# One operand of the expert products in PSUM, and another order of the first stage's work

## The chip, the cores and the metric

The kernel runs on one core of a Trainium2 chip. The metric is the device time of one execution in microseconds (us), given as the median over several executions.

## What is computed

Two layers of a small decoder act on 512 prompt tokens and on 8 sample tokens (one step each, against a cache of 1024 keys and values). Layer 0 has a gated short convolution and a dilated window attention of 8 heads, layer 1 a causal pooling. Each layer ends in an expert retrieval, which is most of the work: for each token and each of 8 heads, 16 of 16384 experts are picked by product keys, and each expert is one row of 1024 numbers in a table `u` and one in a table `v`.

```python
def retrieve(hb):                                   # hb: normalised tokens
    q = (hb @ wq).reshape(chunk, PEER_HEADS, 2, PEER_HALF)
    s = einsum('nhcd,hckd->nhck', q, subkeys)
    sv, si = top_k(s, 16)
    cs, ci = top_k(sv[:, :, 0, :, None] + sv[:, :, 1, None, :], 16)
    expert = i1 * N_KEYS + i2                       # indices taken back from ci, si
    g = softmax(cs)
    act = gelu(einsum('nd,nhkd->nhk', hb, u_tab[expert]))
    return einsum('nhk,nhkd->nd', g * act, v_tab[expert])
```

All numbers are 32-bit floats.

## The kernel before

**Tiles and tasks.** The prompt is cut into four tiles of 128 tokens, one token to a partition. A task is one head of one tile (8 x 4 of them in a layer), and one more task per layer holds the sample's tokens; it has 8 steps in place of 16. In step `k` of a task GpSimd gathers 128 rows of `u` (512 KB) into one of five slots of `RING` and 128 rows of `v` into one of eight (lines 712 to 740, the gather itself is line 715). It reads the indices from SBUF. VectorE multiplies a landed `u` slot with the normalised rows `Hv[:, i + 1, :]` of the tile and sums along the row (`product`, line 1562). It then frees the slot (`u_freed`), for which the next gather waits. ScalarE makes a diagonal matrix of the gates (line 1174), TensorE multiplies it with the landed `v` slot and accumulates in PSUM banks 6 and 7 (`accumulate`, line 1026), and frees the slot (`v_freed`). The gathers of `u` for one task alternate with those of `v` for the task before.

**The rest of the work** is cut into pieces (`pieces`, line 81). `agenda` spreads them over the steps of the tasks ahead of their use, and each engine runs its part of a piece at a fixed place between its own steps: `between` (line 1613) on VectorE also holds a part of the next task's search for its top 16. Only the first stage, up to the first head's scores, is done before any gather (`opening`, line 188). Pieces that go through PSUM take the banks 0 to 4 in turn (`psum_jobs`, line 303); TensorE opens a bank when the engine that read it last has emptied it. Bank 5 collects the attention's outputs of one tile.

**The first stage.** Attention runs over 16 units `m` (two tiles x eight heads). In a unit TensorE does `attend` (scores of unit m+1, transposes of unit m's probabilities at line 762, their product with the values of unit m-1 at line 811), then a projection chunk (`gated`, 16 matmuls, line 780), and in the first eight units also `qrep`, which spreads a sample's query over the partitions (line 841). VectorE does the mask and maximum of unit m+1 (lines 1346 to 1350), waits for ScalarE's exponential (line 1090), and sums it up in `count` (line 1357, semaphore `probs_ready`, for which TensorE's transposes of that unit wait). VectorE's part of `qrep` (`sample_scored`, lines 1382 and 1385) stands ahead of `count` in its queue. It multiplies a block of cached keys with the query and sums over each head. SyncE loads the blocks (`load_kv`, lines 568 to 571): three loads from the cache and one of the sample's own new row, which a DMA takes from `RING` once the projections have made it. The first two blocks are loaded in the piece `own`, behind waits for `kns` and the four `v` chunks.

**SyncE's queue** issues the loads of the inputs (lines 634 to 644), and then, piece by piece in the same order, the weight chunks (line 549, each three chunks ahead of its use), the key blocks and the stores. GpSimd issues sixteen copies of 2 MB from cache to output in the first stage (line 707), paced by the projection chunks, at most two at a time.

Of the kernel before, what the change touches and what calls it, by code (L numbers as in the profile page):

```python
# [35 lines left out]
B = 8  # L36
# [23 lines left out]
NB = 5  # L60
ACC_BANK = 6
U_SLOTS = 5
V_SLOTS = 8
# [17 lines left out]
def pieces(l, b):  # L81
# [15 lines left out]
    if (l, b) == (0, 0):  # L97
# [13 lines left out]
        for m in range(BT * NH + 1):  # L111
            out.append((("attend", b, m), 0.9))
            out.append((("exp", b, m + 1), 0.9))
            if m < 8:
                out.append((gated[m], 2.8))
                out.append((("qrep", m), 1))
            elif m == 8:
                out.append((("tails", b), 1))
                out.append((("weights",), 1))
            else:  # L120
                if m < 13:
                    out.append((gated[m - 1], 2.8))
                out.append((("so", m - 9), 1))
            out.append((("count", b, m + 1), 0.9))
        out.append((("gathered",), 1))
# [177 lines left out]
def psum_jobs():  # L303
    names = [job for piece in all_pieces() for job in jobs_of(piece)]
    return {name: (i % NB, i // NB) for i, name in enumerate(names)}


def build(nc, x_prompt, x_sample, state_conv, state_win_k, state_win_v, state_pool, norm_mix, w_in_ab,
# [5 lines left out]
    with ctx:  # L314
# [126 lines left out]

        PSUM = ctx.enter_context(nc.psum_tensor("PSUM", [P, 8, 512], f32))


# [88 lines left out]
        def _(sp):  # L533
# [17 lines left out]
            def load_norm(e):  # L551
# [4 lines left out]
                sp.dma_start(G[:], src.to_broadcast([P, D])).then_inc(g_loaded, 16)  # L556

            def load_kv(n):

                b, a = n % B, n % 2  # L560
                cache, own = (state_win_k, k_s) if n < B else (state_win_v, v_s)
                if n >= 2:
# [7 lines left out]
                sp.dma_start(kv[0:64, a, 2, :], cache[0, b, :, :].rearrange("(r s) n -> r s n", s=16)[:, 0, :]).then_inc(kv_loaded[a], 16)  # L570
                sp.dma_start(kv[64:65, a, 2, :], own[b:b + 1, :]).then_inc(kv_loaded[a], 16)

            def front(piece):
# [15 lines left out]
                if kind == "own":  # L589
                    wait_emptied(sp, ("kns",))  # L590
                    for c in range(CA):
                        wait_emptied(sp, ("v", 0, c))
                    sp.wait_ge(kv_cleared, 1)
                    load_kv(0)
                    load_kv(1)
                if kind == "qrep":
# [44 lines left out]
            sp.dma_start(conv_st_rows, state_conv[0].rearrange("b j n -> (b j) n")).then_inc(small_loaded, 16)  # L641
            sp.dma_start(sk_nat0, peer_subkeys[0]).then_inc(sk_loaded, 16)
            for t in range(BT, T):
                sp.dma_start(X[:, t + 1, :], x_prompt[0, t * P:(t + 1) * P, :]).then_inc(x2_loaded, 16)
# [98 lines left out]
        def _(pe):  # L743
            opened = []

            def open_bank(name):
                b, use = JOBS[name]
                assert len(opened) == use * NB + b, name
                opened.append(name)
# [456 lines left out]
        def _(dve):  # L1206
# [381 lines left out]
            def add_unit(tau, at, n=P, bank0=ACC_BANK):  # L1588

                dve.wait_ge(v_freed, V_SLOTS + first(tau))  # L1590
                for half in range(2):
                    row = Xf[0:n, at + half * 512:at + half * 512 + 512]
                    last = V.tensor_tensor(row, PSUM[0:n, bank0 + half, :], row, ALU.add)  # L1593
                last.then_inc(acc_added, 1)
# [29 lines left out]

            def tile_unit(l, i):
                for h in range(PH):
                    tau = task(l, i, h)
                    for k in range(TOP):
                        product(tau, Hv[:, i + 1, :], k)
                        between(tau, k)  # L1630
# [18 lines left out]
            for l in range(L):  # L1649
                for i in range(T):  # L1650
                    tile_unit(l, i)
                tau = sample_task(l)
                dve.wait_ge(hrep_moved, 32 * PH * (l + 1))
                for k in range(PAIRS):
                    product(tau, hrep[:], k)
                    for place in places(tau, k):
                        between(tau, place)
# [50 lines left out]
```

## Time and profile before

| | |
|---|---|
| median of 3 runs | 3272.7 us (3269.93 to 3280.29) |
| the profiled execution | 3284.03 us, of which the span of its instructions is 3282.3 us |
| TensorE, VectorE, GpSimd, ScalarE busy | 82%, 64%, 69%, 22% of the span |
| moved by DMA | 1221.30 MB, mean 372 GB/s |
| first gather of `u` | 323.98 us after the start |
| last gather of `v` | 3263.20 us |

In the views, PE is TensorE's matmuls, PEld its weight loads, DVE VectorE, ACT ScalarE, POOL GpSimd, SP SyncE; L715 is line 715 of the kernel. A row of the timeline gives the start in us, the duration in us, the engine, line and operation, and in brackets the idle time before it with what ended it. The windows view gives for each stretch, and in this order, PE, PEld, DVE, ACT and POOL busy in us with their instructions, the granted clock of TensorE as a share of full speed, the busy share of the 16 DMA engines, and what they moved.

### The profile page before, as it was taken

The page shows a single profiled execution, that of the slowest core. Times are in us where ns is not written, and L with a number is a line of the kernel's source. Part 1 is how long each engine was busy: PE and PEld are TensorE (multiplying, and loading weights), DVE is VectorE, ACT ScalarE, POOL GpSimd, SP SyncE. Part 2 cuts the span into 40 slices and gives each one's busy share as a digit, 9 for nine tenths or more (in the row PEclk, how much of TensorE's full clock was granted, in tenths as well). Part 3 has the DMA queues.
Part 4 walks back from the last instruction along what each step waited for, and adds up shares of the span by engine and source line. Part 5 has one row for each costly group of instructions (what it writes and reads, how often), then busy time and mean ns, then how long its engine had stood idle before and what let it go on. Part 6 is the DMA issues. An engine that isn't in the chain of part 4 may idle for free.

```text
span 3282.3 us, 27359 instructions
## 1 busy us (share of the span) xinstructions
PE 2690.1 (82%) x7627; PEld 1302.9 (40%) x7627; DVE 2110.5 (64%) x5181; ACT 721.2 (22%) x1723; POOL 2256.4 (69%) x2128
## 2 busy tenths in 40 slices
PE   7589789999988887877888888777888977777778
PEld 6357446455544442322344334222344422222222
DVE  3343765778576666766666666667666766676664
ACT  1111122323222212212212122122212222222222
POOL 2000767777777776777777677777777777777776
PEclk9789899999999999999999899999999999999999
DMA  7754999999999999999999999999999999999998
GB/s 276 254 201 153 357 381 407 406 378 366 391 403 409 406 409 394 394 355 371 400 409 409 343 379 394 367 367 371 408 409 408 385 386 409 405 396 382 400 406 342
DMA packets 330965, 1221.30 MB, mean 372 GB/s; under 512 B 37980, under 2 KB 38248, under 8 KB 329913
## 3 DMA queue, kind: packets, MB, share of 16 engines
q0 software_dynamic: 300288, 1124.17, 88.1%
q1 hardware_dynamic: 30529, 95.38, 8.1%
q8 instruction: 65, 1.06, 0.1%
q14 instruction: 83, 0.68, 0.1%
HBM read 1213.68 MB, written 38.37 MB: 381 GB/s over the span
## 4 chain that ended last, share of the span: by engine, by line
POOL 49%; issue 16%; DMA 16%; PE 8%; DVE 3%; ACT 0%; DVEq 0%; POOLq 0%; ACTq 0%
POOL RING L715 49%; DMA RING<-in_peer_v,idx 8%; DMA RING<-in_peer_u,idx 7%; PE PSUM L1026 6%; PE PSUM L780 2%; DVE RING L1562 1%; PE PSUM L762 0%; DMA RING<-in_peer_v,pidx 0%; PE PSUM L791 0%; DVE H L1222 0%; PE PSUM L1016 0%; DVE X L1593 0%; DVE H L1235 0%; PE PSUM L800 0%; ACT L1167 0%
## 5 line engine op out<-in xcount | busy, mean ns | idle before, releaser
L1026 PE MATMUL PSUM<-RING,diag 128*128 128x512 f32 (+1 forms) x4160 | 2020.2, 619 | 497.0 <-DMA RING<-in_peer_v,idx 456.2
L1562 DVE CUSTOM_DVE_ANT_0 RING<-RING,H 128x1024 f32<-128x1024 f32 x1024 | 1253.8, 1225 | 823.0 <-DMA RING<-in_peer_u,idx 818.3
L1026 PEld LDWEIGHTS PSUM<-RING,diag 128*128 128x128 f32 (+1 forms) x4160 | 736.0, 191 | 1669.1 <-DMA RING<-in_peer_v,idx 1001.6
L715 POOL DMA_INDIRECT RING<-in_peer_u,idx x1024 | 1083.8, 1058 | 427.3 <-issue 292.8
L715 POOL DMA_INDIRECT RING<-in_peer_v,idx x1024 | 1114.8, 1089 | 318.9 <-issue 298.1
L1174 ACT ACTIVATE diag<-ident,gate 128x128 f32<-128x128 f32 x1024 | 380.8, 395 | 977.4 <-PE PSUM L1026 976.8
L780 PE MATMUL PSUM<-HT,WCH 128*128 128x264 f32 (+1 forms) x1664 | 404.1, 399 | 11.9 <-DVE YT L1457 5.9
L780 PEld LDWEIGHTS PSUM<-HT,WCH 128*128 128x128 f32 x1664 | 326.1, 199 | 87.7 <-issue 33.2
L1068 ACT ACTIVATE YT<-PSUM 128x264 f32<-128x264 f32 (+2 forms) x68 | 27.2, 400 | 616.4 <-PE PSUM L780 602.2
L707 POOL DMA_DIRECT2D out_win_v_sample<-in_state_win_v x8 | 3.9, 493 | 158.1 <-PE PSUM L780 158.1
L1167 ACT ACT_TABLE_LOAD x73 | 93.7, 1283 | 1.3
L762 PE MATMUL PSUM<-ident,H 128*128 128x128 f32 (+1 forms) x200 | 36.4, 308 | 68.8 <-DVE den L1357 45.5
L1562 DVE DVE_READ_ACCUMULATOR2_ANT dots<- 128x1 f32 x1040 | 85.4, 82 | 0.0
L1160 ACT ACT_TABLE_LOAD x66 | 84.7, 1283 | 1.2
L707 POOL DMA_DIRECT2D out_win_k_sample<-in_state_win_k x8 | 4.2, 527 | 91.6 <-PE PSUM L780 70.4
L762 PEld LDWEIGHTS PSUM<-ident,H 128*128 128x128 f32 (+1 forms) x200 | 25.8, 159 | 94.6 <-DVE den L1357 52.1
L1167 ACT ACTIVATE act_h<-dots 128x8 f32<-128x8 f32 x132 | 27.3, 206 | 160.2 <-DVE dots L1562 159.7
L1090 ACT ACTIVATE H<-H,negm 128x128 f32<-128x128 f32 (+3 forms) x32 | 18.0, 562 | 200.7 <-DVE negm L1350 200.7
L1068 ACT ACTIVATE HT<-PSUM 128x512 f32<-128x512 f32 (+3 forms) x43 | 21.2, 493 | 184.3 <-PE PSUM L762 97.8
L780 PE MATMUL PSUM<-YT,WCH 128*128 128x264 f32 (+1 forms) x256 | 59.1, 389 | 0.6 <-DVE YT L1421 0.6
L1016 PEld LDWEIGHTS PSUM<-SKT,YT 128*128 128x128 f32 (+1 forms) x320 | 41.9, 172 | 33.0 <-issue 28.6
L780 PEld LDWEIGHTS PSUM<-YT,WCH 128*128 128x128 f32 x256 | 49.6, 194 | 11.9 <-issue 4.5
(190 smaller groups left out, 1500.1 us busy)
## 6 DMA issues: line engine op xcount, KB each, us to landing
WCH<-in_peer_wq SPq DMA_DIRECT2D x64, 512.0 KB, 6.8
WCH<-in_w_in_ab SPq DMA_DIRECT2D x48, 512.0 KB, 6.7
RING<-in_peer_u,idx POOLq DMA_INDIRECT x1024, 8.9
RING<-in_peer_v,idx POOLq DMA_INDIRECT x1024, 9.0
out_win_k_sample<-in_state_win_k POOLq DMA_DIRECT2D x8, 2046.0 KB, 10.0
out_win_v_sample<-in_state_win_v POOLq DMA_DIRECT2D x8, 2046.0 KB, 8.7
WCH<-in_w_out_ab SPq DMA_DIRECT2D x16, 512.0 KB, 6.4
RING<-in_state_win_k SPq DMA_DIRECT2D x16, 256.0 KB, 5.7
```

The lines of the kernel that those rows point to most:

```text
L707: pool.dma_start(out[0, b, 0:PAST - 1, :].rearrange("r n -> (r n)").rearrange("(a n) -> a n", a=P), src[0, b, 1:PAST, :].rearrange("r n -> ...
L715: pool.indirect_dma_start(rows[:, use % slots, :], None, table.rearrange("l e d -> (l e) d"), bass.IndirectOffsetOnAxis(ap=at, axis=0),).t ...
L762: last = nc.tensor.transpose(out[0:cols, n * width:n * width + rows], src, ident[0:rows, 0:rows])
L780: last = nc.tensor.matmul(out[:, 0:width], w[:, k, :], rows[:, k, 0:width], start=(k == 0), stop=(k == KD - 1))
L1016: last = nc.tensor.matmul(out[0:m, j * P:(j + 1) * P], qp[:, hc % 2, j * P:j * P + m], SKT[:, hc, :], start=True, stop=True)
L1026: last = nc.tensor.matmul(PSUM[0:out_n, bank0 + half, :], diag[0:n, k % DIAGS, 0:out_n], v_rows[0:n, use % V_SLOTS, half * 512:(half + 1) ...
L1068: emptied(nc.scalar.activation(out, src, ACT.Copy, scale=scale), name)
L1090: nc.scalar.activation(S[:, m % 2, 0:w], S[:, m % 2, 0:w], ACT.Exp, bias=negm[:, m % 2:m % 2 + 1]).then_inc(exp_ready, 1)
L1160: nc.scalar.activation(ex[:, par, :], cs[:, par, :], ACT.Exp, bias=ncs[:, par:par + 1], accum_out=exsum[:, par:par + 1]).then_inc(gates_ex ...
L1167: nc.scalar.activation(act_h[:, tau % SETS, part], dots[:, tau % SETS, part], ACT.Gelu).then_inc(gelu_done, 1)
L1174: nc.scalar.activation(diag[:, k % DIAGS, 0:n], selector, ACT.Copy, scale=gate[:, tau % SETS, k:k + 1]).then_inc(diag_ready, 1)
L1562: V.tensor_tensor_reduce(out=u_rows[:, s, :], in0=u_rows[:, s, :], in1=row, scale=1.0, scalar=0.0, op0=ALU.mult, op1=ALU.add, accum_out=do ...
```

## The change

Three things are changed.

- From the third tile of layer 0 on, and for both sample tasks, the rows of a tile that all its products share are first copied once to PSUM (banks 4 and 5), and the products read them there. The copy waits until the last product before it is done. Bank 4 is taken out of the rotation of the pieces from the piece `hT 3` on (the projection to the expert queries of the second half in layer 0), so that four banks are left to them.
- In the first stage `count` stands ahead of `qrep`, of the sample's weights (`tails`, `weights`) and of `so` in the list of pieces. The projection chunks keep their place ahead of it.
- The cache parts of the first two key blocks are loaded at the start of the program, behind the sub-keys and ahead of the second half of the prompt. In the piece `own` only the sample's two own rows are loaded.

```diff
@@ pieces
             if m < 8:
                 out.append((gated[m], 2.8))
+            elif 8 < m < 13:
+                out.append((gated[m - 1], 2.8))
+            out.append((("count", b, m + 1), 0.9))
+            if m < 8:
                 out.append((("qrep", m), 1))
             elif m == 8:
                 out.append((("tails", b), 1))
                 out.append((("weights",), 1))
             else:
-                if m < 13:
-                    out.append((gated[m - 1], 2.8))
                 out.append((("so", m - 9), 1))
-            out.append((("count", b, m + 1), 0.9))
@@ psum_jobs
     names = [job for piece in all_pieces() for job in jobs_of(piece)]
-    return {name: (i % NB, i // NB) for i, name in enumerate(names)}
+    cut = names.index(("hT", 3, 0, 0))
+    uses, jobs = [0] * NB, {}
+    at = -1
+    for i, name in enumerate(names):
+        at = (at + 1) % (NB if i < cut else NB - 1)
+        jobs[name] = (at, uses[at])
+        uses[at] += 1
+    return jobs
@@ build
+        row = PSUM[:, ROW_BANK:ROW_BANK + 2, :].rearrange("p a n -> p (a n)")
@@ sync engine
+            def load_own(n):
+
+                sp.dma_start(kv[64:65, n % 2, 2, :], (k_s if n < B else v_s)[n % B:n % B + 1, :]).then_inc(kv_loaded[n % 2], 16)
...
-                sp.dma_start(kv[64:65, a, 2, :], own[b:b + 1, :]).then_inc(kv_loaded[a], 16)
+                if n >= 2:
+                    load_own(n)
...
-                    sp.wait_ge(kv_cleared, 1)
-                    load_kv(0)
-                    load_kv(1)
+                    load_own(0)
+                    load_own(1)
...
             sp.dma_start(sk_nat0, peer_subkeys[0]).then_inc(sk_loaded, 16)
+            sp.wait_ge(kv_cleared, 1)
+            load_kv(0)
+            load_kv(1)
             for t in range(BT, T):
@@ vector engine
             def tile_unit(l, i):
+                source = Hv[:, i + 1, :]
+                if l or i >= BT:
+                    wait_emptied(dve, [name for name in JOBS if JOBS[name][0] == ROW_BANK][-1])
+                    dve.wait_ge(u_freed, first(task(l, i, 0)) + U_SLOTS)
+                    step(V.tensor_copy(row, source))
+                    source = row
                 for h in range(PH):
                     tau = task(l, i, h)
                     for k in range(TOP):
-                        product(tau, Hv[:, i + 1, :], k)
+                        product(tau, source, k)
                         between(tau, k)
...
                 dve.wait_ge(hrep_moved, 32 * PH * (l + 1))
+                dve.wait_ge(u_freed, first(tau) + U_SLOTS)
+                step(V.tensor_copy(row, hrep[:]))
                 for k in range(PAIRS):
-                    product(tau, hrep[:], k)
+                    product(tau, row, k)
```

## Rows read from the trace of the kernel before

**Rows 1.** Page, first part: busy time, share of the span and instructions of each engine.

```profile
PE 2690.1 (82%) x7627; PEld 1302.9 (40%) x7627; DVE 2110.5 (64%) x5181; ACT 721.2 (22%) x1723; POOL 2256.4 (69%) x2128
```

**Rows 2.** Groups by line and form: busy us, mean ns, idle us before them, releasers.

```profile
L1562 DVE CUSTOM_DVE_ANT_0 RING<-RING,H 128x1024 f32<-128x1024 f32 x1024 | 1253.8, 1225 | 823.0 <-DMA RING<-in_peer_u,idx 818.3 <-DVE sv L1522 0.2
L715 POOL DMA_INDIRECT RING<-in_peer_v,idx x1024 | 1114.8, 1089 | 318.9 <-issue 298.1 <-PE PSUM L1026 20.7
L715 POOL DMA_INDIRECT RING<-in_peer_u,idx x1024 | 1083.8, 1058 | 427.3 <-issue 292.8 <-DVE dots L1562 88.2 <-DVE idx L1556 46.3
```

**Rows 3.** Waits, whole span: us in total, times, longest us.

```profile
DVE RING L1562 <- DMA RING<-in_peer_u,idx: 818.3, 823, 4.4
...
POOL RING L715 <- issue: 600.0, 1964, 2.0
```

**Rows 4.** Timeline of VectorE and GpSimd, 2237 to 2241 us.

```profile
2237.87 1.29 DVE L1593 TENSOR_TENSOR X<-PSUM,X 128x512 f32<-128x512 f32 x2 [2.54 <-PE PSUM L1026]
2238.06 0.94 POOL L715 DMA_INDIRECT RING<-in_peer_u,idx  x1 [0.30 <-issue]
2239.08 1.22 DVE L1562 CUSTOM_DVE_ANT_0 RING<-RING,H 128x1024 f32<-128x1024 f32 x1
...
2239.31 1.79 POOL L715 DMA_INDIRECT RING<-in_peer_v,idx  x1 [0.30 <-issue]
```

**Rows 5.** Windows of the gather phase: two of 50 us, then 1074 to 3258.

```profile
1000.00:1050.00 50.00, 45.28 (x134) 23.75 (x132) 32.09 (x79) 12.62 (x30) 37.57 (x38) 1.00 1.03 409
1400.00:1450.00 50.00, 36.20 (x76) 13.24 (x74) 33.08 (x79) 9.87 (x23) 39.94 (x34) 0.97 0.95 347
1074.00:1796.00 722.00, 585.59 (x1538) 269.37 (x1537) 481.52 (x1175) 161.17 (x391) 548.08 (x514) 0.99 1.01 394
1796.00:1876.00 80.00, 67.67 (x206) 33.80 (x204) 51.01 (x135) 16.53 (x45) 51.23 (x46) 0.93 0.95 351
1876.00:2548.00 672.00, 545.26 (x1381) 239.24 (x1380) 461.50 (x1120) 150.16 (x360) 522.45 (x484) 0.98 1.00 387
2548.00:3258.00 710.00, 554.22 (x1183) 202.91 (x1181) 468.61 (x1145) 161.73 (x377) 544.92 (x531) 0.99 1.02 397
```

**Rows 6.** Timeline around the first `qrep`: SyncE, VectorE, TensorE.

```profile
84.94 6.04 SPq L568 DMA_DIRECT2D RING<-in_state_win_k  x1
...
104.35 1.75 DVE L1382 TENSOR_TENSOR RING<-RING,PSUM 128x1536 f32<-128x1536 f32 x1 [16.91 <-DMA RING<-RING]
...
108.15 0.47 PE L762 MATMUL PSUM<-ident,H 128*128 128x128 f32 x1 [16.00 <-DVE den L1357]
```

**Rows 7.** Timeline of TensorE: one projection chunk at 120 us, one at 205 us.

```profile
120.12 5.47 PE L780 MATMUL PSUM<-HT,WCH 128*128 128x264 f32 x16
...
205.60 3.78 PE L780 MATMUL PSUM<-HT,WCH 128*128 128x264 f32 x16
```

**Rows 8.** Groups by line from 86 to 186 us, columns as in rows 2.

```profile
L780 PE MATMUL PSUM<-HT,WCH 128*128 128x264 f32 x128 | 42.9, 506 | 0.0
...
L1382 DVE TENSOR_TENSOR RING<-RING,PSUM 128x1536 f32<-128x1536 f32 x8 | 14.0, 1754 | 38.8 <-PE PSUM L841 19.7 <-DMA RING<-RING 16.9 <-issue 2.2
L1385 DVE TENSOR_REDUCE SC<-RING 128x24 f32<-128x1536 f32 x8 | 14.0, 1752 | 0.3
L841 PE MATMUL PSUM<-RING,W 8*128 8x512 f32 x16 | 9.0, 640 | 0.0
...
L762 PE MATMUL PSUM<-ident,H 128*128 128x128 f32 x9 | 4.0, 442 | 42.5 <-DVE den L1357 42.5
```

**Rows 9.** Windows of the first stage, columns as in rows 5.

```profile
86.00:108.00 22.00, 5.37 (x21) 3.62 (x21) 4.56 (x8) 1.42 (x5) 0.49 (x1) 0.66 0.87 274
108.00:186.00 78.00, 53.75 (x162) 37.15 (x162) 33.13 (x64) 5.44 (x20) 2.46 (x5) 0.78 0.65 228
201.00:231.00 30.00, 29.51 (x124) 16.74 (x124) 14.99 (x47) 2.34 (x6) 0.99 (x2) 1.00 0.76 276
```

**Rows 10.** SyncE's timeline at the start: a sub-key load, then the later chunk loads.

```profile
5.18 0.52 SPq L642 DMA_DIRECT2D RING<-in_peer_subkeys  x1
...
26.23 33.92 SPq L549 DMA_DIRECT2D WCH<-in_w_in_ab  x8
```

## What the change will do: the prediction

> **What bounds the kernel now.** I read the busy times first, then the groups by line, the waits, the windows, and last single rows of the timeline. By busy time TensorE leads with 82% and GpSimd has 69% [rows 1], but neither figure says what sets the pace. From 324 us on, everything hangs on the gathers. VectorE stands idle for 818 us until a row of `u` lands [rows 2, 3]. GpSimd hardly ever waits for anybody: its 2048 gathers of the prompt cost 1114.8 + 1083.8 = 2198.6 us busy, and ahead of them stand 600 us of "issue", about 0.30 us each, in which it waits for nothing that the profile shows [rows 2, 3]. Waits for a free slot come to 88.2 + 20.7 = 109 us. So GpSimd, which writes the gathers' descriptors, is nearly always at work.
>
> The windows show the second limit. In one stretch of 50 us the DMA engines move 409 GB/s at a busy share of 1.03, in another 347 GB/s at 0.95 [rows 5]. In the first GpSimd does 38 gathers in 37.6 us, in the second 34 in 39.9 us: 0.99 and 1.17 us for one. An undisturbed gather takes 0.94 us [rows 4], so the pair of gather and issue is done in 0.94 + 0.30 = 1.24 us, which would feed 524 KB / 1.24 us = 423 GB/s, above the 409 that the DMA engines reach. Hence the rule of this kernel: where GpSimd runs undisturbed the DMA engines are the bound at 409 GB/s; where its gathers are stretched, GpSimd is.
>
> What stretches them is in rows 4. A gather that starts 0.2 us into VectorE's `X<-PSUM,X` takes 0.94 us. The next one starts 0.23 us into a product (two operands in SBUF), and takes 1.79 us: the product has 0.99 us left, and the gather ends 0.80 us after it. I went through the timelines for the pattern. 549 gathers start with more than 0.2 us of a prompt product to run, and they last 1.38 us on average; the last row of rows 4 is one. 28 start inside an instruction that reads one of its two operands in PSUM, and all take 0.93 or 0.94 us; the second row of rows 4 is one. The mean of 1.07 us over all gathers [rows 2] is this mixture.
>
> Before the gathers, the first stage is bound by a chain through VectorE. Between 86 and 186 us TensorE waits 42.5 us for `count` [rows 8], because VectorE has the sample's product and sum (1.75 + 1.75 us) ahead of it in its queue. The first of these waits is the longest, 16.0 us: the product waits 16.9 us for the own row's DMA, which is behind key loads on SyncE, one of which takes 6.04 us to issue [rows 6].
>
> **The row in PSUM.** It takes the second SBUF operand from 6 x 128 + 16 = 784 products, all after 1074 us. What the gathers lose there is GpSimd's busy time less 0.941 us a gather, over the three long windows: (548.1 - 514 x 0.941) + (522.5 - 484 x 0.941) + (544.9 - 531 x 0.941) = 64.4 + 67.0 + 45.2 = 177 us [rows 5]. Not all of it can come back, since 409 GB/s is next. At that rate the bytes of these windows take 722 x 394/409 = 695.5, 672 x 387/409 = 635.9 and 710 x 397/409 = 689.2 us, so the gain is 26.5 + 36.1 + 20.8 = 83.4 us. GpSimd's own floor, 1529 x 1.245 = 1904 us, is below these 2021 us, so it doesn't bind. The stretch from 1796 to 1876 us, where the layers meet, would give 80 - 80 x 351/409 = 11.3 us more; I count none of it, since GpSimd is busy for only 51 us of 80 there [rows 5], so that slots and not the gather's length hold it. Other instructions with two SBUF operands (the norms, two steps of the search) go on stretching gathers; where a backlog of transfers stands in the queues this is covered. I take 79 us, with ends of 60 and 95.
>
> What it adds is 8 copies of 128x1024 to PSUM. No row shows such a copy. From below it is a half of a product, 0.6 us, from above twice one, 2.45 us [rows 2]; 1536 elements with a PSUM operand take 1.754 us [rows 8], hence about 1.2 us. Behind it in VectorE's queue stands the tile's first product, behind that the slot and a gather of `u`. Eight times 1.2 to 2.5 us, 10 to 20 us, is hidden by VectorE's idle time of about 0.8 us per product [rows 2] and by the five slots: 0 us, and 20 if nothing covered it. The wait for `u_freed` asks for products that VectorE itself has just run, and the one for bank 4 for jobs that ended four tasks earlier. A product that reads PSUM is not shown. The elementwise rows say it costs the same: 1536 elements take 1.754 us with PSUM and 1.752 us without [rows 8]. If it were 0.1 us longer, 78 us of VectorE's work would lie beside some 600 us of its idle time. Four banks in place of five: the expert queries and their scores are 32 jobs in seven tasks or about 3.5 steps each, and are emptied about one step later, so no wait: 0, and not below it.
>
> The Trainium skill, page "VectorE: DVE Perf Modes", section "The TRN2 errata", gives VectorE a fixed 120 cycles from PSUM and 58 from SBUF. That would be an estimated 65 ns a product or 51 us of VectorE's work in all, under the same cover. The rows here don't agree, with 1.754 beside 1.752 us [rows 8].
>
> **`count` ahead of `qrep`, and the early loads.** TensorE's work in a unit of the first eight is the chunk and the `qrep` matmuls and little else. At the clock of this stretch (0.66 and 0.78 of full speed on average, so partly at 2.4 and partly at 1.2 GHz, with waits in every unit) a chunk takes 5.47 us, and 3.78 us where the clock is full [rows 7, 9]. In the new order `probs_ready` comes before the sample's product, and TensorE goes on. If all waits went and the clock stayed up, the gain would be 42.5 us of waits and 42.9 - 8 x 3.78 = 12.7 us of clock [rows 8, 7]: 55 us. Two things take from it. VectorE still needs 3.5 us of sample work, about 0.9 for mask and maximum, 1.1 to wait for the exponential, and 0.3 to 0.7 for `count` and the convolution's input, some 6.2 us a unit. And the transfers need their time: this stretch moves 22 x 0.274 + 78 x 0.228 = 23.8 MB [rows 9], which at 409 GB/s take 58 us. That leaves 100 - 58 = 42 us, or 50 if the cache copies trail behind. The own rows are now first in SyncE's part, but a first issue may again take 6 us there [rows 6]; meanwhile TensorE has a unit of work. If each key block came late (its wait for the sum before, four issues, landing: about 8.7 us a unit), the gain would be 100 - 70 = 30 us. I take 43 us, with ends of 25 and 55. In the units from `weights` on, TensorE already runs without gaps (29.5 of 30 us [rows 9]): 0 to 2 us, taken as 1.
>
> On SyncE six loads move ahead of the prompt's second half, of the norm and of the chunks. One issue takes 0.52 us there, and the next chunk load isn't due before 26.2 us [rows 10]: 3 us of issue and 1.3 MB (3 us at 409 GB/s) beside it, hidden. At 6.04 us an issue it would be 36 us, of which some 18 would delay the projections; the queue is empty then, so I take 0. The gathers begin as much earlier as the first stage is shorter, and all later work is tied to them, so this gain reaches the end in full.
>
> **Sum.** 79 + 43 + 1 = 123 us. Against the profiled execution: 3284.0 - 123 = 3161 us. The median is 11.3 us lower, 3272.7 - 123 = 3150. The rate of 409 GB/s is a floor for both, so if the profiled run lost its 11 us to stretched gathers, the median has less to gain. I take the middle, 3155 us, a gain of 3.6%.
>
> **The rivals.**
> (a) The row frees nothing, because descriptor writing is held up by something that the product keeps, its output in SBUF for example. Then only the first stage gains: 3272.7 - 44 = 3229 us. Against it stand the 28 gathers beside a PSUM operand; `X<-PSUM,X` writes SBUF too [rows 4]. The Trainium skill, page "SBUF — State Buffer", section "Who interferes with whom", says two things. Two SBUF inputs contend with a GpSimd instruction that reads SBUF, which the trace bears out. It also infers that descriptor generation needs the shared write interface only, so that a plain two-operand instruction wouldn't hold it up; by this the result would be rival (a), and the 1.79 us of rows 4 speak against it. Chance 5%.
> (b) The gathers speed up but the slots now hold GpSimd before 409 GB/s, since a burst of VectorE's other work comes more often on an empty queue. Half the gain: 3272.7 - 40 - 44 = 3189 us. For it: 109 us of slot waits already [rows 2]. Chance 8%.
> (c) The first stage stays bound by key blocks or transfers, with the row as forecast: 3272.7 - 79 - 15 = 3179 us. Chance 7%.
> (d) Slower: reading PSUM beside TensorE's writes slows the product. VectorE is busy (481.5 + 51.0 + 461.5 + 468.6)/784 = 1.87 us per product, of 2184/784 = 2.79 us [rows 5], so 0.92 us are free. It decides from a product of 1.225 + 0.92 + 44/784 = 2.20 us. At twice its present length, 2.45 us, VectorE needs 784 x 3.09 = 2423 us in place of 2184: 3272.7 + 239 - 44 = 3468 us. Against it: 0.65 us for 512 elements beside the same matmul stream [rows 4]. Chance 3%.
> (e) More than forecast, the full 95 and 55 us: 3272.7 - 150 = 3123 us. Chance 4%.
>
> **How the numbers follow.** The forecast has 73%, from 3125 to 3188 us, its terms at 60 to 95 and 25 to 55 us but not all at one end. The range of 3125 to 3194 us takes in (b) and (c) in part and leaves (a), (d), (e) and some tails out, nearly 2 in 10. This kernel's measurement tells 0.3%, 10 us, from no change. All cases but (d) are faster by more: 0.95 faster, 0.02 the same (a weak first stage with (a)), 0.03 slower.
>
> **What would show it.** The first gather near 280 us in place of 324; TensorE's wait for `count` nearly gone and the clock up between 86 and 140 us; the products at about 1.22 us with PSUM as operand; the gathers at a mean near 0.96 us from the third tile on and still above 1.1 in the first two; 405 to 409 GB/s in nearly every window after that, with more slot waits on GpSimd. It is wrong if gathers still stretch beside PSUM products, or if the rate stays under 400 with short gathers.

## The result, and the profile after

| | before | after |
|---|---|---|
| median | 3280.45 us (10 runs, 3269.93 to 3292.89) | 3196.41 us (10 runs, 3192.3 to 3208.76) |
| profiled execution | 3284.03 us | 3192.19 us |
| first gather of `u` | 323.98 us | 292.49 us |

The ratio of the medians is 0.9747, with a 95% interval of 0.9728 to 0.9766: 84 us less. The profiled pair differs by 91.8 us. Forecast were 3155 us, a range of 3125 to 3194. The kernel gained, by both of its parts, but each gave some seven tenths of what I had summed, and the time lies 2 us above the range. The forecast was counted from the 3272.7 us of three runs; over ten runs the median before is 3280.45 us, 7.7 us higher.

The page of the changed kernel, its first part (to rows 1) and two rows of its fifth part, and then its groups by line (to rows 2):

```profile
PE 2672.5 (84%) x7627; PEld 1294.9 (41%) x7627; DVE 2122.2 (67%) x5189; ACT 720.6 (23%) x1723; POOL 2081.3 (65%) x2128
...
L1579 DVE CUSTOM_DVE_ANT_0 RING<-RING,PSUM 128x1024 f32<-128x1024 f32 x784 | 956.5, 1220 | 595.6 <-DMA RING<-in_peer_u,idx 568.5
...
L1579 DVE CUSTOM_DVE_ANT_0 RING<-RING,H 128x1024 f32<-128x1024 f32 x256 | 313.2, 1224 | 185.3 <-DMA RING<-in_peer_u,idx 183.7
```

```profile
L732 POOL DMA_INDIRECT RING<-in_peer_v,idx x1024 | 1023.5, 1000 | 323.3 <-issue 287.2 <-PE PSUM L1043 35.8 <-DVE dots L1579 0.3
L732 POOL DMA_INDIRECT RING<-in_peer_u,idx x1024 | 1001.4, 978 | 531.9 <-DVE dots L1579 283.3 <-issue 202.2 <-DVE idx L1573 46.3
...
```

GpSimd is busy 175 us less, and its wait for a free `u` slot went from 88 to 283 us. A product takes 1.220 us with the row in PSUM and 1.224 us with it in SBUF. The windows (to rows 5) run from the first product of the third tile on, cut where the layers meet. The next fence has one gather group of that stretch, and the six copies of a tile's rows, with minimum, median and maximum in ns:

```profile
1039.00:1739.50 700.50, 581.32 (x1538) 267.41 (x1536) 484.24 (x1177) 161.52 (x393) 486.40 (x513) 0.99 1.02 406
1739.50:1820.00 80.50, 67.25 (x203) 33.37 (x202) 54.30 (x139) 16.69 (x42) 45.32 (x48) 0.93 0.92 347
1820.00:2490.00 670.00, 565.68 (x1458) 251.28 (x1457) 481.88 (x1168) 153.76 (x369) 479.44 (x501) 0.98 1.02 405
2490.00:3160.00 670.00, 520.61 (x1091) 186.33 (x1090) 449.59 (x1095) 156.09 (x363) 482.52 (x507) 0.99 1.02 402
```

```profile
L732 POOL DMA_INDIRECT RING<-in_peer_v,idx x780: 934/941/1987, 1039.1 to 3156.2; - x195
L1647 DVE COPY PSUM<-H x6: 1217/1228/1228, 1037.7 to 2804.1; 128x1024 f32<-128x1024 f32 x6
```

This is the pattern of rows 4 with the row in PSUM, a product and the gather that starts 0.60 us into it:

```profile
1099.08 1.22 DVE L1579 CUSTOM_DVE_ANT_0 RING<-RING,PSUM 128x1024 f32<-128x1024 f32 x1 [1.24 <-DMA RING<-in_peer_u,idx]
1099.68 0.94 POOL L732 DMA_INDIRECT RING<-in_peer_u,idx  x1 [0.30 <-issue]
```

In the whole trace 644 gathers start with more than 0.2 us of such a product to run, and they take 0.93 to 0.95 us. The 146 that start so inside a product of the first two tiles, with both operands in SBUF, take 1.44 us on average.

By the sum that gave 177 us before (busy time less 0.941 us a gather), the three long windows now hold 3.7 + 8.0 + 5.4 = 17 us of stretched gathers. The rate is 402 to 406 GB/s instead of 387 to 397, and the share of the DMA engines is 1.02.

In the first stage, this is the stretch of the first eight units, 86 to 157 us, and VectorE's timeline in it (to rows 6 and 9):

```profile
86.00:157.00 71.00, 53.43 (x186) 36.87 (x186) 39.21 (x75) 6.74 (x25) 2.96 (x6) 0.81 0.94 319
```

```profile
95.21 1.75 DVE L1399 TENSOR_TENSOR RING<-RING,PSUM 128x1536 f32<-128x1536 f32 x1 [7.49 <-DMA RING<-RING]
...
111.65 1.75 DVE L1399 TENSOR_TENSOR RING<-RING,PSUM 128x1536 f32<-128x1536 f32 x1 [6.19 <-DMA RING<-RING]
...
127.63 1.75 DVE L1399 TENSOR_TENSOR RING<-RING,PSUM 128x1536 f32<-128x1536 f32 x1 [10.96 <-DMA RING<-RING]
...
139.90 1.75 DVE L1399 TENSOR_TENSOR RING<-RING,PSUM 128x1536 f32<-128x1536 f32 x1 [0.33 <-issue]
```

The sample's product now waits for the own row, a load of 2 KB. TensorE's wait for `count` fell from 42.5 us [rows 8] to 10.2 us over these units, in the waits' list:

```profile
DVE RING L1399 <- DMA RING<-RING: 25.9, 5, 11.0
...
PE PSUM L779 <- DVE den L1374: 10.2, 4, 2.8
...
PE PSUM L817 <- DVE RING L1399: 4.7, 2, 4.4
```

**Where the 91.8 us come from**, cut at the first product of each tile: 31.4 us ahead of the first (329.7 to 298.3 us), 3.8 in the first two tiles (744.4 to 740.6 us), and 56.6 from the third tile on to the last product's end (2183.9 to 2127.3 us). Forecast were 44, 0 and 79. The 56.6 us are spread unevenly: the third and fourth tile of layer 0 gained 6.1 and 15.0 us, the four tiles of layer 1 gained 20.5, 10.2, -0.8 and 6.8.

### The profile page after: what moved, and what is told of

It is laid out like the page before. It is cut to its first block, busy times and chain, and to the rows that moved or that the text cites. A ratio compares the mean times of both kernels' runs of the same rounds, so it can differ in the third digit from the quotient of the medians.

```text
span 3190.4 us, 27375 instructions
## 1 busy us (share of the span) xinstructions
PE 2672.5 (84%) x7627; PEld 1294.9 (41%) x7627; DVE 2122.2 (67%) x5189; ACT 720.6 (23%) x1723; POOL 2081.3 (65%) x2128
## 4 chain that ended last, share of the span: by engine, by line
DMA 41%; POOL 23%; PE 10%; issue 10%; DVE 8%; ACT 0%; DVEq 0%; POOLq 0%; ACTq 0%
DMA RING<-in_peer_u,idx 24%; POOL RING L732 23%; DMA RING<-in_peer_v,idx 16%; PE PSUM L1043 7%; DVE RING L1579 4%; PE PSUM L797 2%; DVE H L1239 1%; DMA RING<-in_peer_v,pidx 1%; DVE H L1252 0%; PE PSUM L930 0%; DVE X L1610 0%; PE PSUM L779 0%; DVE PSUM L1461 0%; DVE PSUM L1460 0%; DVE X L1462 0%
## 5 line engine op out<-in xcount | busy, mean ns | idle before, releaser
L1579 DVE CUSTOM_DVE_ANT_0 RING<-RING,PSUM 128x1024 f32<-128x1024 f32 x784 | 956.5, 1220 | 595.6 <-DMA RING<-in_peer_u,idx 568.5
L732 POOL DMA_INDIRECT RING<-in_peer_u,idx x1024 | 1001.4, 978 | 531.9 <-DVE dots L1579 283.3
L732 POOL DMA_INDIRECT RING<-in_peer_v,idx x1024 | 1023.5, 1000 | 323.3 <-issue 287.2
L1579 DVE CUSTOM_DVE_ANT_0 RING<-RING,H 128x1024 f32<-128x1024 f32 x256 | 313.2, 1224 | 185.3 <-DMA RING<-in_peer_u,idx 183.7
L1363 DVE TENSOR_TENSOR H<-PSUM,MASKED 128x128 f32<-128x128 f32 (+3 forms) x32 | 15.6, 488 | 58.9 <-PE PSUM L817 58.5
```

Of the source, the lines that this page charges most:

```text
L732: pool.indirect_dma_start(rows[:, use % slots, :], None, table.rearrange("l e d -> (l e) d"), bass.IndirectOffsetOnAxis(ap=at, axis=0),).t ...
L1579: V.tensor_tensor_reduce(out=u_rows[:, s, :], in0=u_rows[:, s, :], in1=row, scale=1.0, scalar=0.0, op0=ALU.mult, op1=ALU.add, accum_out=do ...
```

## The experiments

**1. Is the sum made of two independent parts?** One kernel has the row in PSUM alone, one has both changes of the first stage alone, and one has only the list's new order, with the loads of the first blocks back in `own`. The edits undo the other hunks of the diff, for example:

```diff
@@ row_only: SyncE, piece own
-                    load_own(0)
-                    load_own(1)
+                    sp.wait_ge(kv_cleared, 1)
+                    load_kv(0)
+                    load_kv(1)
...
@@ first_stage_only: tile_unit, and the same for the sample task
...
-                    step(V.tensor_copy(row, source))
-                    source = row
```

> The row in PSUM alone: the order of the first stage and the key loads are as before. The changed kernel's two profiles differ by 91.8 us, of which 31.5 us lie before the first gather and 60.6 us behind it. Theory A (the two parts add up; the row frees the gathers' descriptors and the DMA engines' 409 GB/s take the rest of the gain): first gather at 324 us as before, mean gather near 0.99 us, time 0.981 to 0.985 of before (50 to 62 us less). Rival B (part of the later gain comes from the first stage, because cache copies and weights that were pushed back ran beside the first gathers): under 45 us less, and the first two tiles take as long as before.

> The first stage's change alone: count ahead of the sample's work and the early loads of the first two key blocks, products read SBUF as before, five banks throughout. Theory A: first gather at 292 us, the tiles take as long as before, time 0.989 to 0.992 of before (26 to 36 us less). Rival B: more than 40 us less.

> Count ahead of the sample's work alone; all four loads of the first two key blocks stay in the piece own. If the wait for the sample's own row is one of issuing and moving the loads ahead of it, the first product waits as before until about 104 us in place of 95, and the first gather comes 5 to 9 us later than with both (298 to 301 us): time 0.991 to 0.994. If the own row is late because of the cache copies that run beside it, the early loads bring under 2 us.

Measured, against a median of 3279.96 us before: row alone 3225.43 us, 0.9832 (0.981 to 0.9855); first stage alone 3247.0 us, 0.9906 (0.9879 to 0.9933); new order alone 3259.8 us, 0.9932 (0.9905 to 0.9959). The parts add up: 0.9832 x 0.9906 = 0.974, beside 0.9747 for the whole. The early loads are worth some 12 us of the first gather, more than the 5 to 9 us expected, and the medians with and without them are 13 us apart. The first gather starts at 293.50 us with both, and here without them:

```profile
305.61 1.01 POOL L729 DMA_INDIRECT RING<-in_peer_u,idx  x1 [46.48 <-DVE idx L1570]
```

Without them, the first sample product still waits 16.05 us for its own row, as before [rows 6]:

```profile
108.58 1.75 DVE L1396 TENSOR_TENSOR RING<-RING,PSUM 128x1536 f32<-128x1536 f32 x1 [16.05 <-DMA RING<-RING]
```

**2. Is it the operand's place?** The copies, their waits and the four banks stay, but the products read SBUF.

```diff
                     step(V.tensor_copy(row, source))
-                    source = row
...
@@ sample task
-                    product(tau, row, k)
+                    product(tau, hrep[:], k)
```

> The changed kernel in all but one thing: the tile's rows are copied to PSUM, with the same waits and four banks, but every product reads them in SBUF as before. It tells the operand's place from all that comes with it. Theory A (only the place matters): the gathers are stretched as before (mean 1.07 us), the gain behind the first gather is gone, and what is left is the first stage's: time 0.989 to 0.994, equal to the first-stage kernel within 5 us; this also bounds the price of eight copies and of one bank less. Rival (the copies and four banks cost something, or the wait shifts the phase of products and gathers): more than 5 us from the first-stage kernel.

3256.27 us, 0.992 (0.9894 to 0.9946). That is the time of the first stage alone within the intervals, and the gathers are long again:

```profile
L732 POOL DMA_INDIRECT RING<-in_peer_v,idx x1024 | 1134.6, 1108 | 317.9 <-issue 292.9 <-PE PSUM L1043 25.0
L732 POOL DMA_INDIRECT RING<-in_peer_u,idx x1024 | 1074.7, 1050 | 416.1 <-issue 296.3 <-DVE dots L1579 73.3 <-DVE idx L1573 46.5
```

So the gain of the row is due to where the product reads it. Between the two medians lie 9 us, more than the 5 us that were expected at most; 4 us of them are there at the first gather already (297.67 against 293.50 us), which the copies can't reach, and from the third tile on the traces differ by 3 us. What the copies, waits and lost bank cost is therefore not told apart from zero.

**3. What holds the units of the first stage?** The small own rows queue beside copies of 2 MB that GpSimd issues. This kernel takes the four copies out of the first four attention units and ties as many to later projections; two others start one chunk earlier. Nothing else is changed.

```diff
-            pace = ([("p", 0, "q", 1), ("p", 0, "q", 3), ("p", 0, "k", 1), ("p", 0, "k", 3), ("v", 0, 1), ("v", 0, 3)]
-                    + [("p", 0, "c", c) for c in range(CA)] + [("p", 0, "x", 1), ("p", 0, "x", 3)]
-                    + [("p", 0, "b", 0), ("p", 0, "b", 2), ("wo", 0, 1), ("wo", 0, 5)])
+            pace = ([("p", 0, "q", 1), ("p", 0, "q", 3), ("p", 0, "k", 1), ("p", 0, "k", 3), ("v", 0, 0), ("v", 0, 2)]
+                    + [("p", 0, "x", 1), ("p", 0, "x", 3), ("p", 0, "b", 0), ("p", 0, "b", 2)]
+                    + [("wo", 0, c) for c in (1, 3, 5, 7)] + [("skT", 0, 3), ("hT", 1, 1, 1)])
```

> The changed kernel, with GpSimd's cache copies paced otherwise: none of the sixteen copies of 2 MB is tied to the first four units any more (four of them run beside the output projection and the first queries instead, two start one chunk earlier). In the changed kernel the own rows of the sample land 11 to 17 us after their issue in the units that have a copy and about 4 us in the others. Theory A (the copies delay the small key loads): own rows land in 3 to 6 us, the eight units take 50 to 56 us in place of 71, the first gather comes at 274 to 282 us in place of 292, time 0.969 to 0.972 of before. Rival B (SyncE's issue or VectorE's 6.2 us a unit is the limit): the units stay above 65 us and the time at 0.974.

3185.85 us, 0.9725 (0.9694 to 0.9755). The lists of DMA issues show the cause. First the copies of one output and the own rows in the changed kernel, 96 to 158 us (KB each, median us from issue to landing), then here, 84 to 140 us, where two copies are left in all:

```profile
out_win_v_sample<-in_state_win_v POOLq DMA_DIRECT2D x4, 2046.0 KB, 10.9
...
RING<-RING SPq DMA_DIRECT2D x7, 2.0 KB, 10.6
```

```profile
out_win_k_sample<-in_state_win_k POOLq DMA_DIRECT2D x2, 2046.0 KB, 10.1
...
RING<-RING SPq DMA_DIRECT2D x10, 2.0 KB, 3.7
```

Two consecutive sample products of this kernel, its window, and its first gather:

```profile
95.19 1.75 DVE L1399 TENSOR_TENSOR RING<-RING,PSUM 128x1536 f32<-128x1536 f32 x1 [0.48 <-issue]
100.70 1.75 DVE L1399 TENSOR_TENSOR RING<-RING,PSUM 128x1536 f32<-128x1536 f32 x1 [0.50 <-issue]
...
279.97 1.00 POOL L732 DMA_INDIRECT RING<-in_peer_u,idx  x1 [25.40 <-DVE idx L1573]
```

```profile
84.00:137.00 53.00, 45.45 (x186) 31.32 (x186) 38.30 (x72) 6.35 (x25) 0.98 (x2) 0.94 0.74 249
```

The same work takes 53 us instead of 71, one unit takes 5.51 us, and TensorE's clock is 0.94 of full. A part is given back: at 225 to 240 us TensorE waits 4.9 us for `w_out_ab` chunks beside the moved copies. The first gather is 12.5 us earlier, within what was expected, but two other kernels with the same list (in experiment 6) have their first product 5 and 11 us later than this one, so a single trace is no measure of it. Taken together the traces agree on the cause: from the first to the eighth sample product it is 42 to 43 us in all three kernels with the copies moved, and 56 to 65 us in the seven that have the changed kernel's first stage. Their first gathers start at 280.0 to 291.1 us (285 on average) and at 290.3 to 301.3 us (295). The medians of this kernel and the changed one are 10.6 us apart; the ratio is a little less of a gain than expected, and the two intervals overlap.

**4. Bytes or GpSimd?** The rows of `v` are gathered with 960 numbers in place of 1024, in the changed kernel and in the kernel before. Both leave out the experts' part of the last 64 columns and fetch other rows than asked; the matmuls and adds of these columns are left out too.

```diff
-                    rows[:, use % slots, :], None, table.rearrange("l e d -> (l e) d"),
+                    rows[:, use % slots, 0:n], None,
+                    table.rearrange("l e d -> (l e d)")[0:L * NE * n].rearrange("(e d) -> e d", d=n),
...
```

> The changed kernel with rows of v of 960 numbers in place of 1024 (other rows are fetched, and the last 64 columns get no expert output): 3.1% fewer bytes in all gathers, GpSimd's work per gather unchanged. Theory A (from the third tile on the DMA engines' 409 GB/s is the bound; undisturbed GpSimd could do 423): the tiles from the third on get about 1.5 to 2.5% shorter, down to GpSimd's own floor of 1.245 us a gather plus its slot waits; 35 to 55 us less than the changed kernel in all, 0.958 to 0.964 of before. Rival B (slots and VectorE's bursts are the bound): under 15 us less than the changed kernel.

> The same shorter rows of v in the kernel before. If GpSimd's stretched gathers are the bound there in about half of the time, the shorter rows bring clearly less than in the changed kernel: 10 to 30 us less than before, 0.991 to 0.997. If the DMA engines are the bound in both, as much as in the changed kernel (35 us or more).

Changed kernel: 3124.11 us, 0.9532 (0.9494 to 0.9569), 72 us below itself with whole rows, more than expected. 61.7 us of it lie from the third tile on; 32.8 KB less in each of 780 gathers are 62 us at 409 GB/s. Kernel before: 3300.96 us, 1.0067 (1.0041 to 1.0093), 18 us above itself, where a small gain was expected. The first tile of layer 1, in the changed kernel with short rows, then in the kernel before with short rows:

```profile
1751.00:2074.00 323.00, 257.80 (x675) 111.92 (x673) 250.45 (x598) 75.25 (x180) 239.73 (x251) 0.96 1.01 397
```

```profile
1819.00:2182.00 363.00, 268.37 (x673) 114.28 (x674) 248.56 (x596) 74.85 (x178) 284.34 (x248) 0.94 0.95 349
```

The change has moved the bound. With the row in PSUM the kernel follows the bytes; before it, fewer bytes bring nothing, since GpSimd's gathers are stretched, here to a mean of 284.34/248 = 1.15 us. That they got longer than in the kernel before (272 us for 247 in the same tile) I had not expected. A gather is stretched when it starts inside a product, so the moments of both matter. That the shorter transfers shift these moments for the worse is my reading and isn't shown.

**5. The row from the second tile on.** Banks 3 and 4 hold the row from the second tile on, and three banks are left to the pieces.

```diff
-ROW_BANK = 4
+ROW_BANK = 3
...
-    cut = names.index(("hT", 3, 0, 0))
+    cut = names.index(("hT", 2, 0, 0))
...
-        at = (at + 1) % (NB if i < cut else NB - 1)
+        at = (at + 1) % (NB if i < cut else NB - 2)
...
-                if l or i >= BT:
...
+                if l or i >= 1:
...
```

> The row in PSUM from the second tile on: banks 3 and 4 hold it and the pieces of the second half take three banks. In the changed kernel the second tile takes 369 us, of which its bytes at 409 GB/s need 358, and its gathers lose 36 us to stretching. Theory A: the stretching goes, the tile takes 360 to 364 us, 5 to 9 us less than the changed kernel, time 0.971 to 0.973 of before. Rival B (three banks are too few: TensorE waits for an emptied bank within the attention's pieces and the v slots are freed late): the second tile gets longer, 0.975 to 0.985.

3190.57 us, 0.9724 (0.9695 to 0.9753). The second tile in the changed kernel, then here:

```profile
670.00:1039.00 369.00, 333.34 (x1029) 177.05 (x1029) 262.92 (x645) 94.20 (x220) 280.36 (x260) 1.00 1.01 396
```

```profile
675.00:1038.00 363.00, 331.99 (x1023) 177.97 (x1024) 262.71 (x644) 92.85 (x216) 247.35 (x260) 0.99 1.02 404
```

33 us of GpSimd's time bring only some 6 us of the tile's: the DMA engines were at 396 GB/s already. That is the size expected, and three banks cost nothing that can be seen. But the tile's time wavers by as much: in the nine traces in which it reads whole rows from SBUF it takes 369.1 to 379.8 us (373.2 on average), and in the three in which it reads PSUM 363.8, 363.8 and 369.9 us. The median's interval overlaps that of the changed kernel.

**6. The add between two tiles.** Above its floor, the stretch from the third tile on has lost time that was still to be explained. In the changed kernel's trace VectorE waits 29.8 us for TensorE ahead of the adds of finished tiles (line 1610), while GpSimd runs out of slots. One edit puts each add behind the second product of the next task. One kernel joins experiments 3 and 5, and one joins all three.

```diff
                         product(tau, source, k)
+                        if h == 1 and k == 1 and i:
+                            add_unit(tau - 1, i * D)
+                        elif h == 1 and k == 1 and l:
+                            add_unit(tau - 1, 0, B)
                         between(tau, k)
-                    if h == 0 and i:
-                        add_unit(tau, i * D)
-                    elif h == 0 and l:
-                        add_unit(tau, 0, B)
```

> The changed kernel with the row in PSUM from the second tile on and the copies of 2 MB moved out of the attention units, both together. Theory: the two act in different stages and add up. Alone the moved copies gave 10.5 us against the changed kernel and the second tile 6 us, so 3180 us, ratio 0.969 to 0.972. Rival: an earlier first gather only brings the same transfers forward and one of the two gains is lost again: 3186 to 3190 us, 0.9725 or more.

> The changed kernel; the finished tile is added to X (line 1610) after the second product of the next task and no longer between two tasks. Theory: what is left of the time above the transfers at 409 GB/s (37 us from the third tile on) comes in good part from this add: VectorE waits 28.8 us before it for TensorE in nine adds, GpSimd meanwhile runs out of free slots and the transfer queue runs empty. With the wait gone 8 to 18 us come back: 3179 to 3188 us, ratio 0.969 to 0.972, and VectorE's wait before line 1610 falls below 8 us. Rival one: the queue holds enough transfers to cover it, nothing moves: 3196 us, 0.974 to 0.975. Rival two: TensorE, which waits for the add before it opens the next sum (24 us now), waits longer and slots of v run out in place of those of u: 3200 us or more, 0.9755 and above.

> The three together: row in PSUM from the second tile on, the copies moved, the add after the second product of the next task. Theory that the add's wait costs 8 to 18 us: 8 to 18 us below the kernel without that last edit, so about 3162 to 3172 us, ratio 0.964 to 0.967. Rival (the add's wait is covered): the same as that kernel within 0.15%, 0.969 to 0.972.

Measured, against 3275.16 us before: experiments 3 and 5 together 3183.26 us, 0.9722 (0.9699 to 0.9745); the add alone 3204.98 us, 0.9781 (0.9767 to 0.9796); all three 3176.89 us, 0.9707 (0.9688 to 0.9727), the lowest median of the kernels that leave nothing out, 0.9707/0.9747 = 0.4% below the changed kernel. That experiments 3 and 5 add up can't be told: their sum would be about 3180 us, and the first gather of this trace is 11 us later than in experiment 3. The waits, first for experiments 3 and 5 together, then with the add moved as well:

```profile
PEld PSUM L1043 <- DVE X L1610: 17.6, 7, 3.2
DVE X L1610 <- PE PSUM L1043: 29.3, 10, 8.6
```

```profile
PEld PSUM L1043 <- DVE X L1610: 30.1, 8, 5.3
DVE X L1610 <- PE PSUM L1043: 17.9, 3, 8.6
```

VectorE's wait fell by 11 us, not to the 8 us that I had expected, and TensorE's for the add rose by 12. From the third tile on the kernel with all three needs 2124.3 us and the one without the moved add 2127.0: a gain of 2.7 us where I had expected 8 to 18. My theory of the residue falls, but for those 3 us. In the kernel with the add alone this stretch is 2.8 us shorter too; but in its trace the first product comes 9 us later and the second tile takes 11 us more.

The traces show where. The 9 us lie in the first stage, which the edit can't reach: the third sample product waits 20.4 us for its own row, which was issued at 106.4 us:

```profile
125.39 1.75 DVE L1399 TENSOR_TENSOR RING<-RING,PSUM 128x1536 f32<-128x1536 f32 x1 [20.42 <-DMA RING<-RING]
```

The second tile is longer in both kernels with the moved add: 379.8 us, the longest of the nine, and 369.9 us with all three edits beside 363.8 without the add. Behind the one add of this tile, which stands at 718 us in both of the latter, the rate falls, first without the moved add and then with it, at the same distance from the tile's start:

```profile
728.30:759.30 31.00, 31.00 (x106) 17.57 (x105) 26.87 (x67) 8.84 (x19) 21.39 (x24) 1.00 1.02 397
```

```profile
723.00:754.00 31.00, 31.00 (x106) 17.52 (x105) 22.77 (x54) 9.21 (x19) 17.61 (x19) 1.00 0.92 347
```

So the moved add seems to cost some 6 us in the second tile and to gain 3 from the third on. That rests on one trace of each kernel, and whether the kernel with the add alone has its median 9 us above the changed kernel's for these two reasons isn't shown.

**7. The copies of the sample's rows.** The changed kernel has a spot where GpSimd works at its full pace and the DMA engines at a share of 1.02, and still only 333 GB/s are moved:

```profile
2544.37 10.97 SPq L630 DMA_DIRECT2D hrep<-H  x16
```

```profile
2540.00:2570.00 30.00, 19.25 (x37) 6.63 (x35) 15.25 (x37) 4.48 (x11) 16.48 (x17) 0.84 1.02 333
```

These sixteen loads spread the sample's eight rows over 128 partitions. Fifteen of them are left out in layer 1, so that most of its sample products work on rows of layer 0.

```diff
-                    for h in range(2 * PH):
+                    for h in range(2 * PH if piece[1] == 0 else 1):
...
-                dve.wait_ge(hrep_moved, 32 * PH * (l + 1))
+                dve.wait_ge(hrep_moved, 32 * PH + 16 * l)
```

> The changed kernel, with the sample's normalised rows copied to hrep once in layer 1 and not sixteen times (fifteen loads of 32 KB out of eight partitions are left out, so layer 1's sample products work on layer 0's rows for most heads). In the changed kernel's trace GpSimd works at its full pace while these loads and two stores of the finished tile run, the DMA engines are busy at a share of 1.02, and still only 333 GB/s are moved in the 30 us from 2540 us. Theory: these small loads slow the gathers beside them. Then that stretch moves 395 GB/s or more, and 4 to 6 us go: the last tile but one takes 338 to 340 us in place of 344, ratio 0.972 to 0.974. Rival: the gathers' own rows are slow there, or the two stores cost it: the stretch stays below 350 GB/s and the tile takes 343 to 344 us, ratio 0.974 to 0.976.

3190.43 us, 0.9723 (0.9694 to 0.9751), and the same 30 us:

```profile
2540.00:2570.00 30.00, 23.91 (x57) 9.41 (x56) 22.18 (x55) 6.09 (x15) 22.61 (x23) 0.94 1.01 395
```

This kernel's tile starts 7 us later; the 30 us from 2547 us move 398 GB/s. The tile takes 336.8 us where it took 344.1, and 343.3 to 344.6 us in all ten other traces with whole rows. So 480 KB of loads, 1.2 us at 409 GB/s, cost 7 us. The two stores that stand behind them are still there, so they are not the cause. The kernel before has the same spot, and I could have read it there:

```profile
2620.00:2650.00 30.00, 20.34 (x45) 7.47 (x44) 18.25 (x48) 5.39 (x13) 23.60 (x21) 0.82 1.00 325
```

## Why the prediction was right and wrong

**The mechanism of the row was right.** Rival (a) is refuted twice: the row alone gives 54.5 us, and the same copies with products that read SBUF give nothing. All 644 gathers that start inside a product with a PSUM operand take their 0.94 us. The Trainium skill, page "SBUF — State Buffer", section "Who interferes with whom", has two SBUF inputs contend with a GpSimd instruction that reads SBUF, and so far the traces agree. What it infers from there, that a plain two-operand instruction leaves descriptor generation alone, the second experiment contradicts for these gathers. They also read their indices from SBUF, so which of a gather's accesses is held up isn't shown. Rival (d) is refuted by the 1.220 us. The fixed cost that the Trainium skill, page "VectorE: DVE Perf Modes", section "The TRN2 errata", gives for PSUM over SBUF doesn't show in 1220 against 1224 ns.

**The step that failed first is the term of 79 us for the row: it measured 56.6, below its low end of 60.** I counted 83.4 us down to 409 GB/s and allowed 4 us for places below it. The windows after the change say what is lost against 409: 700.5 x 3/409 + 80.5 x 62/409 + 670 x 4/409 + 670 x 7/409 = 5.1 + 12.2 + 6.6 + 11.5 = 35 us. The 12.2 where the layers meet I had left out of the gain, rightly. The other 23 us should have been 4. I took the best window of 50 us as the rate of the whole stretch, and took every place below it for one that GpSimd caused. Some were not: one held the `hrep` loads, 7 us of the tile, in the kernel before too. That tile gained nothing at all (343.3 to 344.1 us). The moved add gave back another 3. The remaining 13 or so, 1 to 3 in each tile, aren't explained; 4 of them I had allowed.

Rival (b) was right that slot waits would grow, by 195 us, and wrong that they would cost: nearly all of it is GpSimd waiting for a DMA queue that is full, at a share of 1.02. Its half of the gain, 40 us, was too little.

**The second step is the 43 us of the first stage: with the later units it measured 31.4, not 44.** Of my bounds, the one by key blocks (8.7 us a unit, 70 us for eight, a gain of 30) was the nearer: the eight units took 71 us. The middle that I took charged the transfers only by bytes, 58 us at 409 GB/s. But the last load of each block is the own row, and it lands 10.6 us after its issue beside the 2 MB copies, 3.7 us without them. Three times VectorE is 6 to 11 us late by it, and TensorE with it. Moving the copies frees 18 us of this stretch, and units follow each other in 5.51 us, less than the 6.2 us that I had summed for VectorE. So rival (c) had the right cause at too small a gain (15 us). The clock came up from 0.72 on average between 86 and 157 us to 0.81, so still partly at 1.2 GHz, and to 0.94 where the copies were moved; it rose as the waits fell.

**Held as forecast:** the two parts add up; the copy takes 1.23 us (forecast 1.2), and copies and four banks cost nothing that is told from zero; what the first gather gains stays to the end. The SyncE loads at the start delay nothing that shows: 293.50 us against 305.61 with and without them. **The point and the range.** The forecast point was missed because what (b) and (c) stood for both came true in part, where I had taken them as alternatives: together 22 + 13 us. The range was missed by 2 us for another reason. Counted from 3272.7 us it stood for gains of 79 to 148 us, and the measured 84 us lie inside; the time lies above because the median before is 7.7 us higher than the one I started from.

## What to carry to other kernels

Where GpSimd writes descriptors all the time, let VectorE's long instructions read one operand from PSUM, and do it where the DMA engines are not yet full: 33 us of GpSimd's time were worth 6 us in a tile at 396 GB/s, and 37 us were worth 20.5 in one at 371. Before a floor by bytes is used, read the windows at a full DMA share and see whether all of them reach the rate; small loads between partitions may hold a queue for several times their bytes. A small load that a chain waits for should not be issued beside large copies: price its landing time there, not its bytes.

## What was not expected of the hardware

- Sixteen loads of 32 KB, each from the same eight partitions, took the rate of 30 us from 395 to 333 GB/s.
- Fewer bytes made the kernel before slower, 1.0067 (1.0041 to 1.0093), by longer gathers.
- The second tile, where products still read two SBUF operands, took 369.2 us in one trace and 375.4 in another of a kernel whose work is the same up to there. The third tile took 353.7 to 354.4 us in the eight traces that read whole rows and the row from PSUM, and 355.3 to 360.4 in the four that read it from SBUF. The tiles with stretched gathers are also those whose time wavers.
- A load of 2 KB landed 19 us after its issue beside copies of 2 MB in one trace (issued at 106.4 us, used at 125.4), and after 3.7 us in the median where four of the copies were moved away.
